# A hybrid recurrent and convolution block on one core: smaller first loads, another first pass over the first weight chunk, and another order of issue in the first body and ahead of the projection of branch A

## The edit

The first loads are cut: tile 0 of x comes second, ahead of the parameters, then half of weight chunk 0, tile 1, the other half, and the rest, with chunk 1 between the x tiles. TensorE multiplies the second half of the tokens (which holds no meta tokens) of chunk 0 first. In the first body ScalarE takes the first tap of convolution A from VectorE, both engines handle tiles 8 to 11 ahead of weight chunk 9 and tiles 12 to 15 ahead of chunk 10, and the scaling of ma moves behind both. The first three chunks of pa are loaded ahead of the four parts of `ya`.

```diff
+            def first_loads():
+                sp.dma_start(meta_x, meta_channels).then_inc(meta_loaded, 16)
+                sp.dma_start(channels[:, 0, :], x_channels[:, 0, :]).then_inc(first_x_loaded[0], 16)
+                sp.dma_start(params[:, :, :], parameters).then_inc(params_loaded, 16)
+                w = w_in_v[:, 0:4, COL_XA:COL_XA + 256]
+                sp.dma_start(raw_v[:, 0, 0:2, :], w[:, 0:2]).then_inc(first_w_loaded, 16)
+                sp.dma_start(channels[:, 1, :], x_channels[:, 1, :]).then_inc(first_x_loaded[1], 16)
+                sp.dma_start(raw_v[:, 0, 2:4, :], w[:, 2:4]).then_inc(raw_loaded[0], 16)
+                for n in range(1, 4):
+                    sp.dma_start(channels[:, 2 * n:2 * n + 2, :],
+                                 x_channels[:, 2 * n:2 * n + 2, :]).then_inc(x_loaded[n], 16)
+                    if n == 1:
+                        sp.dma_start(raw_v[:, 1], w_in_v[:, 4:8, COL_XA:COL_XA + 256]).then_inc(raw_loaded[1], 16)
...
+                elif n == A0 + 2:
+                    sp.wait_ge(lo_ready, chunk(NX - 1, S3) + 1)
...
-            load_pa(0)
-            load_ya(0)
-            load_pa(1)
-            load_ya(1)
-            load_ya(2)
-            load_ya(3)
-            for m in range(2, 4 * PAIRS):
+            for m in range(3):
+                load_pa(m)
+            for n in range(4):
+                load_ya(n)
+            for m in range(3, 4 * PAIRS):
                 load_pa(m)
...
+            def first_chunk():
+                hi, lo = cut_at(0)
+                def passes(weights, parts, h):
+                    for k in range(4):
+                        if weights is hi and h:
+                            if k != 1 and k != 3:
+                                pe.wait_ge(first_hi_ready if k == 0 else hi_ready, 1)
+                            pe.wait_ge(raw_x_lo, k + 1)
+                        for m in range(2):
+                            for part in parts:
+                                last = pe.matmul(psum[:, 2 * m + h, 0:HALF], weights[:, k, m * P:(m + 1) * P],
+                                                 part[:, k, h * HALF:(h + 1) * HALF],
+                                                 start=k == 0 and weights is hi and part is x_hi, stop=False)
+                    return last
+                passes(hi, (x_hi, x_lo), 1)
+                pe.wait_ge(meta_lo, 1)
+                passes(hi, (x_hi, x_lo), 0)
+                pe.wait_ge(lo_ready, 1)
+                passes(lo, (x_hi,), 1)
+                passes(lo, (x_hi,), 0).then_inc(multiplied, 1)
...
 (ScalarE, first body)
-                raw_tiles(range(0, 2))
+                raw_tiles(range(0, 1))
                 act.wait_ge(meta_normed, 1)
                 act.activation(x_hi[:, :, 0:META], meta_x, ACT.Copy).then_inc(meta_hi, 1)
-                cut_hi(0, 0)
+                act.wait_ge(first_w_loaded, 16)
+                act.activation(hi[:, 0:2, :], raw_v[:, 0, 0:2, :], ACT.Copy).then_inc(first_hi_ready, 1)
+                raw_tiles(range(1, 2))
+                act.wait_ge(raw_loaded[0], 16)
+                act.activation(hi[:, 2:4, :], raw_v[:, 0, 2:4, :], ACT.Copy).then_inc(hi_ready, 1)
                 raw_tiles(range(2, 8))
                 square_tiles(range(0, 4))
                 cut_hi(0, 1)
...
                 cut_gates_hi(0)
+                for t in range(2):
+                    act.wait_ge(norm_lo_pool, t + 1)
+                    begin_conv_a(0, t)
                 cut_c_hi(0, 0)
                 cut_hi(0, 8)
                 norm_tiles_hi(8)
                 cut_c_hi(0, 1)
-                cut_hi(0, 9)
+                norm_tiles_hi(9)
                 act.wait_ge(norm_lo_pool, 7 - LO_BY_DVE)
                 read_gates(0, 0)
                 cut_c_hi(0, 2)
-                norm_tiles_hi(9)
+                cut_hi(0, 9)
+                read_gates(0, 1)
+                norm_tiles_hi(10)
                 cut_hi(0, 10)
-                read_gates(0, 1)
+                cut_c_hi(0, 3)
                 for t in range(2):
                     act.wait_ge(ma_scaled, t + 1)
                     act.activation(first_ma[:, t, :], psum[:, 4 + t, :], ACT.Sigmoid).then_inc(first_ma_gated, 1)
-                norm_tiles_hi(10)
-                cut_c_hi(0, 3)
                 cut_hi(0, 11)
                 read_gates(0, 2)
...
 (VectorE, first body)
                 cut_lo(0, 7)
-                dve.wait_ge(norm_lo_pool, 1)
-                conv_a_taps(0, range(KA), (0,), conv)
+                conv_a_taps(0, range(1, KA), (0,), conv)
                 cut_gates_lo(0)
                 cut_c_lo(0, 0)
                 norm_tiles(8)
                 cut_lo(0, 8)
                 cut_c_lo(0, 1)
-                dve.wait_ge(norm_lo_pool, 2)
-                conv_a_taps(0, range(KA), (1,), conv)
+                conv_a_taps(0, range(1, KA), (1,), conv)
+                norm_tiles(9)
+                cut_c_lo(0, 2)
                 cut_lo(0, 9)
-                norm_tiles(9)
-
+                norm_tiles(10)
+                cut_lo(0, 10)
+                cut_c_lo(0, 3)
                 group_done(0, 8)
                 for t in range(2):
                     dve.tensor_tensor(psum[:, 4 + t, :], psum[:, 4 + t, :], total[:, :], ALU.mult)\
                         .then_inc(ma_scaled, 1)
-                cut_c_lo(0, 2)
-                cut_lo(0, 10)
-                norm_tiles(10)
-                cut_c_lo(0, 3)
                 cut_lo(0, 11)
```

More of the change, by code:

```diff
@@ L220, in hybrid_trunk @@
         params_loaded, meta_loaded = sem("params_loaded"), sem("meta_loaded")
-        x_loaded = [sem(f"x_loaded{n}") for n in range(PAIRS)]
+        first_x_loaded, first_w_loaded = [sem(f"first_x_loaded{j}") for j in range(2)], sem("first_w_loaded")
+        first_hi_ready = sem("first_hi_ready")
+        x_loaded = {n: sem(f"x_loaded{n}") for n in range(1, PAIRS - 1)}
         x_reloaded = [sem(f"x_reloaded{t}") for t in range(TT)]
@@ L270, in hybrid_trunk @@
         p_ready = sem("p_ready")
-        merged_summed = [sem(f"merged_summed{s}") for s in range(2)]
         merged_loaded = [sem(f"merged_loaded{g}") for g in range(PAIRS)]
@@ L431, in body @@
                 for p, source in enumerate(sources):
+                    if p < 2:
+                        continue
                     if x_too and p < 4:
-                        for n in (2 * p, 2 * p + 1) if p else (0,):
-                            sp.dma_start(channels[:, 2 * n:2 * n + 2, :], x_channels[:, 2 * n:2 * n + 2, :])\
-                                .then_inc(x_loaded[n], 16)
+                        for n in (4, 5) if p == 2 else (6,):
+                            tiles = slice(2 * n, 2 * n + 2 if n < 6 else CT)
+                            sp.dma_start(channels[:, tiles, :], x_channels[:, tiles, :]).then_inc(x_loaded[n], 16)
                     wait(sp, lo_ready, plus(b * BODY, p + 1 - RING))
@@ L441, in body @@
                     sp.dma_start(to, source).then_inc(raw_loaded[p % RING], 16)
-                    if x_too and p == 0:
-                        sp.dma_start(channels[:, 2:4, :], x_channels[:, 2:4, :]).then_inc(x_loaded[1], 16)
             def columns(view, start):
                 return [view[:, 4 * q:4 * q + 4, ds(start, 256)] for q in range(4)]
-            sp.dma_start(meta_x, meta_channels).then_inc(meta_loaded, 16)
-            sp.dma_start(params[:, :, :], parameters).then_inc(params_loaded, 16)
+            def first_loads():
[11 more added lines that the diff above has]
+                        sp.dma_start(raw_v[:, 1], w_in_v[:, 4:8, COL_XA:COL_XA + 256]).then_inc(raw_loaded[1], 16)
+            first_loads()
             body(0, [c for col in (COL_XA, COL_MA, COL_GB, COL_VB) for c in columns(w_in_v, col)], x_too=True)
@@ L873, in gate_round @@
                 last.then_inc(gates_multiplied, 1)
+            def first_chunk():
[18 more added lines that the diff above has]
+                passes(lo, (x_hi,), 0).then_inc(multiplied, 1)
             def first_body():
-                pe.wait_ge(meta_lo, 1)
-                for g in range(4):
+                first_chunk()
+                for g in range(1, 4):
                     multiply(0, g, all_tokens(((0, 1), (2, 3))), g, raw_x=True)
@@ L1043, in raw_tiles @@
                 for j in tiles:
-                    act.wait_ge(x_loaded[j // 2], 16)
+                    act.wait_ge(x_loaded[min(j // 2, PAIRS - 2)] if j > 1 else first_x_loaded[j], 16)
                     act.activation(x_hi[:, j, META:T], channels[:, j, :], ACT.Copy,
@@ L1073, in first_body @@
             def first_body():
-                raw_tiles(range(0, 2))
+                hi = cut_at(0)[0]
+                raw_tiles(range(0, 1))
                 act.wait_ge(meta_normed, 1)
                 act.activation(x_hi[:, :, 0:META], meta_x, ACT.Copy).then_inc(meta_hi, 1)
-                cut_hi(0, 0)
+                act.wait_ge(first_w_loaded, 16)
[3 more added lines that the diff above has]
```

(23 more changed lines are left out.)

## The computation

```python
h = jnp.concatenate([meta_b, x], axis=1)
hn = rms_norm(h, norm_g[l])
z = jnp.einsum("btd,dn->btn", hn, w_in[l])            # seven parts of 2048 columns
xa, sa, vb, gb, sb, ma, mb = jnp.split(z, SPLIT_IDX, axis=-1)
ya = causal_depthwise_conv(xa, conv_a_w[l], conv_a_b[l])   # 4 taps
ya = rg_lru(ya, ...)                                  # two gates by 128x128 blocks, then a scan over tokens
pa = jnp.einsum("btc,cd->btd", ya * jax.nn.silu(sa), w_proj_a[l])
yb = causal_depthwise_conv(vb * jax.nn.sigmoid(gb), conv_b_w[l], conv_b_b[l])   # 31 taps
yb = jax.nn.silu(layer_norm(yb, ...)) * jax.nn.silu(sb)
merged = jax.nn.sigmoid(ma) * pa + jax.nn.sigmoid(mb) * (yb @ w_proj_b[l])
h = h + merged @ w_out[l]
return rms_norm(h, final_g)[:, N_META:, :]
```

## Where the time went without the edit

| | before |
|---|---|
| median of 3 runs | 1760.83 us |
| the profiled execution, its own time | 1761.53 us |
| its span in the trace | 1759.7 us |
| PE busy | 1740.8 us (99%) |
| DVE busy | 1315.6 us (75%) |
| ACT busy | 868.9 us (49%) |
| POOL busy | 297.2 us (17%) |
| granted TensorE clock, mean | 0.997 |
| chain that ended last | PE 93%, DVE 4%, ACT 1% |

### Its profile

The page is one execution under the profiler, slowest core; times in us unless marked ns, Lnnn a source line. Parts: engine busy times, 40 slices in busy tenths (PEclk is TensorE's granted clock), DMA queues, the critical chain, the costliest instruction groups (busy, mean ns, idle before and its releaser), DMA issues.

```text
span 1759.7 us, 26383 instructions
## 1 busy us (share of the span) xinstructions
PE 1740.8 (99%) x10796; PEld 1572.1 (89%) x10796; DVE 1315.6 (75%) x1562; ACT 868.9 (49%) x1106; POOL 297.2 (17%) x330
## 2 busy tenths in 40 slices
PE   9899999999999999999999999999999999999998
PEld 8899999999999988888888888888788888888886
DVE  7969888888888888788878878898633288775431
ACT  6556556565565523555555555556422254443322
POOL 0502213112122100111211112221100111120000
PEclk9999999999999999999999999999999999999999
DMA  6247768667686564877765767685667579857422
GB/s 209 89 124 161 185 162 180 144 152 180 163 175 145 145 190 140 208 215 221 211 164 162 200 180 197 184 216 153 239 219 243 173 209 207 198 170 237 146 82 96
DMA packets 285385, 311.02 MB, mean 177 GB/s; under 512 B 9425, under 2 KB 239953, under 8 KB 284113
## 3 DMA queue, kind: packets, MB, share of 16 engines
q1 hardware_dynamic: 211024, 188.21, 33.8%
q0 software_dynamic: 74240, 121.13, 31.8%
HBM read 235.38 MB, written 44.56 MB: 159 GB/s over the span
## 4 chain that ended last, share of the span: by engine, by line
PE 93%; DVE 4%; ACT 1%; issue 1%; DMA 0%; SPq 0%; DVEq 0%; ACTq 0%
PE psum L904 28%; PE psum L803 25%; PE psum L764 17%; PE psum L807 13%; PE psum L996 7%; PE psum L1010 3%; PE psum L871 1%; DVE t_parts L1843 0%; DVE region L1944 0%; DVE x_parts L1718 0%; DVE region L1557 0%; ACT x_parts L1045 0%; DVE w_lo L1718 0%; DMA region<-in_x_channels 0%; DVE region L1736 0%
## 5 line engine op out<-in xcount | busy, mean ns | idle before, releaser
L1240 ACT ACTIVATE w_hi<-raw 128x1024 fp32r<-128x1024 f32 x110 | 116.2, 1057 | 282.5 <-PE psum L764 135.8
L1491 DVE SCALAR_TENSOR_TENSOR region<-region,params 128x512 f32<-128x512 f32 x368 | 250.7, 747 | 0.0
L1711 DVE TENSOR_TENSOR w_lo<-raw,w_hi 128x1024 fp32r<-128x1024 f32 x110 | 134.9, 1227 | 128.1 <-ACT w_hi L1240 128.1
L904 PE MATMUL psum<-x_parts,w_hi 128*128 128x264 f32 x1792 | 227.1, 284 | 0.0
L904 PEld LDWEIGHTS psum<-x_parts,w_hi 128*128 128x128 f32 x1792 | 222.0, 188 | 0.0
L1718 DVE TENSOR_TENSOR w_lo<-region,w_hi 128x1024 fp32r<-128x1024 f32 x108 | 131.9, 1223 | 69.0 <-ACT w_hi L1256 68.8
L1718 DVE TENSOR_TENSOR x_parts<-region,x_parts 128x1024 fp32r<-128x1024 f32 x108 | 131.9, 1223 | 56.4 <-ACT x_parts L1256 56.2
L904 PE MATMUL psum<-x_parts,t_parts 128*128 128x264 f32 x1344 | 167.9, 284 | 0.0
L904 PEld LDWEIGHTS psum<-x_parts,t_parts 128*128 128x128 f32 x1344 | 165.2, 188 | 0.0
L803 PE MATMUL psum<-t_parts,w_hi 128*128 128x512 f32 x576 | 144.8, 393 | 0.2 <-ACT aux L1294 0.2
L803 PE MATMUL psum<-t_parts,x_parts 128*128 128x512 f32 x576 | 144.4, 393 | 0.0
(11 more groups left out here) (224 smaller groups left out, 3100.5 us busy)
## 6 DMA issues: line engine op xcount, KB each, us to landing
raw<-in_w_in SPq DMA_DIRECT2D x112, 512.0 KB, 4.0
region<-in_w_in SPq DMA_DIRECT2D x56, 1024.0 KB, 6.1
wide<-region POOLq DMA_DIRECT2D x98, 256.0 KB, 4.8
region<-in_w_proj_b SPq DMA_DIRECT2D x16, 1024.0 KB, 8.6
raw<-in_w_out SPq DMA_DIRECT2D x32, 512.0 KB, 3.8
raw<-in_w_proj_a SPq DMA_DIRECT2D x31, 512.0 KB, 3.9
region<-in_w_in POOLq DMA_DIRECT2D x28, 512.0 KB, 7.9
sigmoid_spill<-wide POOLq DMA_DIRECT2D x16, 512.0 KB, 3.3
```

Of the source, the lines that this page charges most:

```text
L904: last = pe.matmul(psum[:, bank + h, 0:HALF], weights[:, k // 2, (k % 2) * P:(k % 2 + 1) * P], part[:, KH * half + k, h * HALF:(h + 1) * H ...
L1240: act.activation(cut_at(n)[0], raw_at(n).rearrange("p (k n) -> p k n", k=4), ACT.Copy).then_inc(hi_ready, 1)
L1491: ins = dve.scalar_tensor_tensor(conv_b[:, t, :], moved, w, conv_b[:, t, :], ALU.mult, ALU.add)
L1711: dve.tensor_tensor(lo, raw_at(n).rearrange("p (k n) -> p k n", k=4), hi.bitcast(F32), ALU.subtract).then_inc(lo_ready, 1)
```

## Expected

With TensorE busy for 99% of the span, the change could only fill or open its gaps: -1.0 + 1.75 - 2.0 = -1.25 us, with 0.75 us allowed for TensorE restarting, gave 1760.3 us, range 1757.0 to 1763.5.

## On the chip

The edit hardly moved the run time (+0.24%).

The changed kernel took 1764.95 us (median of 15 runs, 1764.22 to 1766.61) against 1760.17 us for the kernel before (median of 15): slower by a ratio of 1.0024, with a 95% interval of 1.0017 to 1.0032. The profiled executions took 1765.40 and 1761.53 us; they differ by 3.87 us, the medians by 4.78, so 0.9 us of the difference in the medians is not in these two traces.

A forecast was written before the change was run, and what follows sets the result against it.

The forecast's parts named there:

- the first: Start, before chunk 1: tile 0 and the parameters about 1 us earlier, ScalarE's list no shorter; 1.0 us off.
- the second: First body: chunk 9 behind tiles 8 to 11 on ScalarE, chunk 11 near 85.8 us, not 84.05; 1.75 us lost.
- the third: pa: the late third load, now ahead of `ya`, ends the fourth chunk's wait of 2.04 us; 2.0 us off.
- The wait of 3.27 us for `c_lo`: First body: this wait goes, as two taps, the cut of chunk 9 and the scaling of ma leave its path.
- the restart: First body: TensorE restarting after the long pause; 0.75 us allowed.
- the way to a slower time: First body: pause 3 us longer, then 1.2 GHz adding some 2 us to chunk 9; 1765.0 us; chance of slower 0.11.
- the earlier matmuls of chunk 0: Start: they only lengthen TensorE's wait for chunk 1; no size given.
- the premise that a change can only fill or open gaps: Whole kernel: TensorE is busy 99% of the span, so only its gaps can change.

## Afterwards

### Why the prediction was wrong

The prediction gave 1760.3 us, 1757.0 to 1763.5, and no change that counts; the kernel took 1764.95 us against 1760.17, slower by 0.2 to 0.3%. Of its three terms the first had the wrong sign, the second was far too small, and the third was right in its mechanism and half its size.

**The main cause is the order in the first body.** ScalarE now rounds tiles 8 to 11 ahead of cutting weight chunk 9 and of reading gate round 0, and tiles 12 to 15 ahead of cutting chunk 10, though chunk 9 reads only tiles 4 to 7 and chunk 10 only tiles 8 to 11. TensorE stood still for 7.75 us ahead of round 1, until round 0 was read, and 1.61 us more ahead of chunk 9, until it was cut, and the way from chunk 1 to chunk 11 took 73.77 us instead of 68.03: 5.74 us lost. With ScalarE's and VectorE's lists put back in the old order alone, the rest of the change kept, the kernel took 1758.49 us. With only the reading of round 0 and the two weight cuts moved ahead of the tiles on ScalarE and VectorE, it took 1759.27 us. With the reading and the cut of chunk 9 moved, but not that of chunk 10, it took 1763.73 us, and a pause of 7.10 us stood ahead of chunk 10 instead. The reading of round 0 and the cut of chunk 9 were not moved one without the other.

**The step that failed in the first body was a size, not the mechanism.** The wait of 3.27 us for `c_lo` did go, as forecast. The prediction saw that chunk 9 would stand behind tiles 8 to 11 and put its start at 72.2 us, a pause of some 8 us, and 1.75 us of loss at chunk 11, with 0.75 us more for the restart: 2.5 us where 5.74 were lost. Less the 2.40 us that the start was late, chunk 9 came at 74.47 us, 2.3 us after its forecast: the last tile ended 0.9 us later than forecast (68.9 against 68.0 us) and the steps behind it took 5.6 us instead of 4.2, with round 1 at the lower clock. Then the hi matmuls of chunk 9 took 6.22 us instead of 4.05, 2.17 us more, at a granted clock of 0.50. From the start of chunk 9 to that of chunk 11 it took 15.32 us, where 13.6 were forecast; with extra matmuls in the pause, which kept the clock at 1.00, it took 14.21, so about 1.1 us of this is the clock. The sum had no term for this clock, only the 0.75 us for the restart; it stood in the way to a slower time, a pause 3 us longer and the lower clock behind it, 1765.0 us. The first body went much that way. That the figure is the measured time to 0.05 us is luck: it left out the errors of the start and of pa, which partly cancel. The trace of before had shown the lower clock twice, in rows that the prediction doesn't use: in the 4 us windows after the wait of 3.27 us in the first body the clock was 0.81 and 0.76, and after the wait of 2.04 us in pa 0.86 and 0.71. The prediction called the clock full in every slice of before, but a slice is 44 us long and its digit 9 says 0.9 or more.

**The start cost 2.4 us; the prediction took 1.0 us off.** It reasoned that the first tile and the parameters come earlier and that ScalarE's list is no shorter, and held the list to run without a pause, as before. The first tile did start 1.35 us earlier, at 5.09 us. But ScalarE then waited four times, 3.39 us together, 2.90 us of it for loads that now stood further back in the queue: its cut of chunk 1 came at 17.32 us instead of 14.93. The load of weight chunk 1, which used to stand behind x tiles 2 to 7, had moved ahead of tiles 4 to 7, and the loads in small pieces put the issue of tiles 2 and 3 at 3.58 us instead of 2.60. With that one load put behind the tiles again, the wait of 1.39 us for tiles 4 and 5 went, ScalarE cut chunk 1 at 15.42 us and chunk 1 started at 16.52 us instead of 18.42; the median of the time fell by 0.69 us, to 1764.26. With the whole old start, the kernel took 1763.74 us.

The prediction also held that the earlier matmuls of chunk 0 would only lengthen the wait for chunk 1. They brought a wait of 2.19 us inside chunk 0 and a clock of 0.65 from 12 to 16 us behind it, where it was 1.00 before, so chunk 0 was done no earlier than the cut of chunk 1. Two other executions with this start tell the two limits apart. With both weight cuts moved ahead of the tiles, chunk 0 ran at full clock and was done 1.59 us early, and chunk 1 still started at 18.38 us, when it was cut. With the matmuls that fill the pause, the clock was 0.50 from 12 to 16 us, the cut was done at 18.72 us, and chunk 0 held chunk 1 back until 19.45. So the loads alone make the 2.4 us, and a lower clock in chunk 0 can add to them.

**pa gave back 4.17 us; the prediction took 2.0 us.** It had the mechanism right: the third chunk's load, issued ahead of the four loads of 1 MB, ends the wait of 2.04 us. The chunk behind that wait had also run partly at the lower clock: from its start to the next chunk's it took 7.15 us (1258.47 to 1265.62) and takes 5.44 now (1264.06 to 1269.50). The 1.71 us between them is the rest but for 0.4 us of smaller gaps ahead of the third and the fourth chunk. These 1.71 us come out of TensorE's busy time, not out of the 19 us that it left unused: the premise that a change can only fill or open gaps was too narrow, here as in chunk 9.

By the traces the three errors, 3.4 us in the start and 3.2 in the first body on one side and 2.2 in pa on the other, add up to 4.4 us: a change of -0.5 us was forecast, and the traces differ by 3.9. The medians differ by 4.8 us; the last 0.9 us isn't located.

### What to carry to other kernels

Before one engine's list is reordered, write beside each entry which step of the busiest engine it releases, and when: the reading of a gate round, some 2 us with its table load, put behind four tiles that it doesn't need stopped TensorE for 7.75 us. When one such place is mended, look at the next: with the reading and the cut of chunk 9 moved ahead, a weight cut of 1 us behind the next four tiles stopped TensorE for 7.10 us and took most of the gain. A wait of TensorE can cost more than its own length where the clock falls behind it (1.71 us more in pa; in chunk 9 2.17 us, of which about 1.1 us reached chunk 11), so read the granted clock in windows of a few us after each wait, before and after.

### What the hardware showed that was not expected

Waits of 2 us are enough for the lower clock, but not each time. In the kernel before, the windows behind the wait of 3.27 us in the first body and behind that of 2.04 us in pa (the granted clock is the third number from the end):

```profile
72.00:76.00 4.00, 2.50 (x13) 2.36 (x14) 4.00 (x3) 1.88 (x5) 2.36 (x2) 0.81 0.00 0
76.00:80.00 4.00, 4.00 (x28) 4.00 (x28) 3.13 (x4) 2.73 (x5) 3.15 (x2) 0.76 0.44 135
...
1256.00:1260.00 4.00, 1.96 (x7) 1.23 (x7) 1.64 (x2) 3.28 (x4) 0.00 (x0) 0.86 0.02 4
1260.00:1264.00 4.00, 4.00 (x14) 3.22 (x13) 3.38 (x6) 0.00 (x0) 1.84 (x3) 0.71 0.67 223
```

With the old order put back in the first body, a wait of 2.16 us ahead of gate round 2 left the clock at 1.00 in every window that follows, and chunk 10 took 6.09 us. With both weight cuts moved ahead of the tiles, a wait of 2.17 us at the same place was followed by one of 1.08 us; the clock was 0.50 from 76 to 80 us, and chunk 10 took 8.54 us. Around the wait of 7.75 us in the changed kernel the clock was 0.50 in every window from 68 to 80 us; 0.50 and 1.00 are the two levels, 1.2 and 2.4 GHz, and the windows between them are means over both. The Trainium skill, "TensorE: Matmul & The Clock Gate", Part 1, says that the array falls to 1.2 GHz when idle. The traces agree, with the windows at 0.50 of the changed kernel.

VectorE's instructions with two inputs from SBUF stretch while GpSimd subtracts. Three taps of convolution A of the changed kernel took 2.36 us with GpSimd idle, and 4.32 us when it subtracted beside the first two of them:

```profile
54.85 2.36 DVE L1603 SCALAR_TENSOR_TENSOR region<-region,params 128x528 f32<-128x528 f32 x3
...
59.57 6.03 POOL L691 TENSOR_TENSOR x_parts<-region,x_parts 128x512 fp32r<-128x512 f32 x3 [5.72 <-ACT x_parts L1097]
...
62.65 4.32 DVE L1603 SCALAR_TENSOR_TENSOR region<-region,params 128x528 f32<-128x528 f32 x3
```

The Trainium skill, "SBUF — State Buffer", section "Who interferes with whom", says that a VectorE instruction with two SBUF inputs contends with a GpSimd instruction that reads SBUF. The traces agree, here by 4.32 against 2.36 us, and by 6.80 against 3.76 us for tiles 12 to 15, which VectorE normed with GpSimd at work throughout when only the reading of round 0 and the cut of chunk 9 were moved ahead.

Once some loads are under way, the order of issue decides what the engines get: in both kernels the queues moved about 300 to 420 GB/s from 3 to 18 us, at a DMA share of 0.8 to 1.2, so an early load of chunk 1 could only come at the cost of the tiles behind it.
